# Order of ScalarE's work in an attention stop: exponentials ahead of the issue of the probability loads

### Which function is being tuned?

```python
s = jnp.einsum('brnqhd,brnkhd->brnhqk', qs, kb) * (HEAD_DIM ** -0.5)
s = jnp.where(valid, s, -jnp.inf)
m = jnp.max(s, axis=-1, keepdims=True)
e = jnp.exp(s - m)
l = jnp.sum(e, axis=-1, keepdims=True)
o = jnp.einsum('brnhqk,brnkhd->brnqhd', e / l, vb)
lse = (m + jnp.log(l))[..., 0]
```

### What was edited?

In a stop ScalarE did, in this order: the loads of the preceding stop's probabilities, the exponentials of this stop, the taking of the attended results. Now the exponentials come first, then the loads, then the taking. The stores of the row statistics, which are part of `exp_block` in the last block of a unit, move with the exponentials. The semaphores and counts are the same.

```diff
         def attention_stop(l, parts):
             for unit, i in parts:
-                if 1 <= i <= stops_of(unit):
-                    fetch_probs(l, unit, i - 1)
-            for unit, i in parts:
                 if i < stops_of(unit):
                     for j in blocks_of(unit, i):
                         exp_block(l, unit, j)
+            for unit, i in parts:
+                if 1 <= i <= stops_of(unit):
+                    fetch_probs(l, unit, i - 1)
             for unit, i in parts:
                 if i >= 2:
                     for j in blocks_of(unit, i - 2):
                         take_attended(l, unit, j)
```

### Where does the old version spend its time?

The page is one execution under the profiler, slowest core; times in us unless marked ns, Lnnn a source line. Parts: engine busy times, 40 slices in busy tenths (PEclk is TensorE's granted clock), DMA queues, the critical chain, the costliest instruction groups (busy, mean ns, idle before and its releaser), DMA issues.

```text
span 3060.2 us, 39370 instructions
## 1 busy us (share of the span) xinstructions
PE 2993.5 (98%) x14012; PEld 2413.4 (79%) x14012; DVE 2112.7 (69%) x2868; ACT 1027.7 (34%) x1879; POOL 1948.8 (64%) x1630
## 2 busy tenths in 40 slices
PE   8999899999999999988999999999999999999999
PEld 7777788888888887766788888888888777788887
DVE  6657495556888865665575557889769988797223
ACT  4122253333444420222343333444431345302102
POOL 5632358888999557422458888998545544486574
PEclk9999999999999999999999999999999999999999
DMA  5555435446444322646244446554211100111112
GB/s 167 158 136 160 116 100 165 151 152 248 154 152 165 81 87 75 165 120 195 63 135 152 152 158 231 156 152 156 57 45 49 29 27 28 32 47 50 45 62 83
DMA packets 462609, 356.21 MB, mean 116 GB/s; under 512 B 136784, under 2 KB 390736, under 8 KB 460880
## 3 DMA queue, kind: packets, MB, share of 16 engines
q1 hardware_dynamic: 333216, 222.34, 24.2%
q10 hardware_dynamic: 129200, 131.37, 13.5%
HBM read 250.55 MB, written 99.94 MB: 115 GB/s over the span
## 4 chain that ended last, share of the span: by engine, by line
PE 54%; DVE 2%; DMA 1%; ACTq 1%; ACT 1%; issue 1%; SPq 0%; DVEq 0%
PE ring L1588 9%; PE ring L1590 8%; PE ring L1589 8%; PE ring L1833 2%; PE ring L1834 2%; PE ring L1832 2%; PE ring L1865 2%; PE ring L1866 2%; PE ring L1867 2%; PE aux L1588 2%; PE aux L1589 1%; PE aux L1590 1%; PE aux L1979 1%; PE aux L1952 1%; DMA probs_scratch<-probs 1%; PE aux L1865 1%
## 5 line engine op out<-in xcount | busy, mean ns | idle before, releaser
L1295 POOL TENSOR_TENSOR w_hi<-w_raw,ones_r 128x512 fp32r<-128x512 f32 (+3 forms) x296 | 329.1, 1112 | 610.1 <-PE ring L1590 536.8
L1298 POOL TENSOR_TENSOR w_lo<-w_raw,w_hi 128x512 fp32r<-128x512 f32 (+3 forms) x296 | 378.0, 1277 | 23.2
L1588 PE MATMUL ring<-Q_hi,w_hi 128*128 128x512 f32 x752 | 300.1, 399 | 0.0
L1590 PE MATMUL ring<-Q_hi,w_lo 128*128 128x512 f32 x752 | 293.3, 390 | 0.0
L1589 PE MATMUL ring<-Q_lo,w_hi 128*128 128x512 f32 x752 | 293.0, 390 | 0.0
L1588 PE MATMUL ring<-P_hi,w_hi 128*128 128x512 f32 x656 | 267.5, 408 | 1.8 <-DVE P_lo L2711 1.2
L1589 PE MATMUL ring<-P_lo,w_hi 128*128 128x512 f32 x656 | 256.9, 392 | 0.0
L1590 PE MATMUL ring<-P_hi,w_lo 128*128 128x512 f32 x656 | 256.6, 391 | 0.0
L3217 DVE SCALAR_TENSOR_TENSOR conv_out<-conv_in,taps,conv_out 128x1021 f32<-128x1021 f32 (+29 forms) x120 | 187.9, 1612 | 0.2
L1588 PEld LDWEIGHTS ring<-Q_hi,w_hi 128*128 128x128 f32 x752 | 141.1, 188 | 53.9 <-issue 26.3
L1590 PEld LDWEIGHTS ring<-Q_hi,w_lo 128*128 128x128 f32 x752 | 141.2, 188 | 30.2
(11 more groups left out here) (488 smaller groups left out, 8501.8 us busy)
## 6 DMA issues: line engine op xcount, KB each, us to landing
hid_scratch<-stages SPq DMA_DIRECT2D x196, 256.0 KB, 2.1
w_raw<-in_w_in SPq DMA_DIRECT2D x84, 512.0 KB, 3.9
w_raw<-in_w_down SPq DMA_DIRECT2D x64, 512.0 KB, 3.8
p_slot<-hid_scratch ACTq DMA_DIRECT2D x50, 512.0 KB, 4.7
q_slot<-hid_scratch ACTq DMA_DIRECT2D x48, 512.0 KB, 4.6
probs_scratch<-probs ACTq DMA_DIRECT2D x40, 512.0 KB, 3.2
probs_t<-probs_scratch ACTq DMA_DIRECT2D x160, 128.0 KB, 3.0
w_raw<-in_w_up SPq DMA_DIRECT2D x36, 512.0 KB, 4.6
```

The lines of the kernel that those rows point to most:

```text
L1295: g.tensor_tensor(w_hi[:, slot, ks], w_raw[:, slot, ks], one.broadcast_to([P, width, P]), ALU.mult).then_inc(w_hi_ready, 1)
L1298: g.tensor_tensor(w_lo[:, slot, ks], w_raw[:, slot, ks], w_hi[:, slot, ks].bitcast(F32), ALU.subtract).then_inc(w_ready, 1)
L1588: t.matmul(o, wh, xh, start=first, stop=False)
L1590: return t.matmul(o, wl, xh, start=False, stop=last)
```

### What were the times without the change?

| | |
|---|---|
| median of three runs | 3061.46 us (3058.57 to 3062.06) |
| profiled execution | 3061.96 us, span 3060.2 us |
| TensorE (PE) busy | 2993.5 us, 98% |
| VectorE (DVE) busy | 2112.7 us, 69% |
| ScalarE (ACT) busy | 1027.7 us, 34% |
| GpSimd (POOL) busy | 1948.8 us, 64% |
| exponentials (L2231) | 192, from 86.0 to 1456.8 us of the span |

### Did it help?

Run time went up by 0.65%.

| | before | after |
|---|---|---|
| median | 3061.76 us (3058.57 to 3062.07, four runs) | 3082.78 us (3081.9 to 3083.39, four runs) |
| ratio to before | | 1.0065, 95% interval 1.0051 to 1.0079 |
| profiled execution, span | 3061.96 us, 3060.2 us | 3082.99 us, 3081.3 us |
| TensorE busy | 2993.5 us | 3000.7 us |

The change costs 21.0 us.

A forecast was written before the change was run, and what follows sets the result against it. TensorE, busy 98% of the span, was taken to bound the attention stretches. The sum 3 + 3.4 + 6 - 2.8, about +9.5 us, gave 3071 us; the prediction was 3070 us, between 3058 and 3080.

The forecast's parts named there:

- Slower, by loads that start later: Probability loads, needed by TensorE at the next stop, wait for this stop's scores; slower by over 0.2%, chance 0.60.
- the last stop with scores: Statistics stores also precede the loads, which serve at 332.9 against TensorE's start at 329.82: 3.1 us, 6 us both layers.
- The stop that the sum left out: Last stop of unit 4: no price of its own, taken at 0 to 0.5 us lost like the ordinary stops.
- the ordinary stops: Exponentials end about 5 us after TensorE's start, about where loads start already: 0 to 0.5 us lost each, 3 us in all.
- the first stop of unit 2: Eight exponentials end at 176.3, loads serve at 180.7 against TensorE's start at 179.04: 1.7 us a layer, 3.4 us.
- the strongest way to the other side: Stores up to 3 us sooner halve the 21.0 us of load waits: about 3051 us; faster by over 0.2%, chance 0.12.
- The gain at the 7.5 us wait for a taken result: TensorE's single wait before attended-value products shortens by eight exponentials of 0.34 us: 2.8 us gained.

### Why was the prediction right in its direction and wrong in its size?

The main cause: the stores of the row statistics moved ahead of the probability loads together with the exponentials. They wait until the exponentials have finished, which the loads need not, and the loads went behind them; the harm is largest where another queue reloads 3 MB at the same time. With these stores put behind the loads, and everything else of the change kept, the kernel took 3058.64 us, 0.9980 of the kernel before (0.9967 to 0.9993), where the change as made takes 1.0065 of it (1.0051 to 1.0079).

A layer's attention has six units, 0 to 5, each with four stops that have scores, units 2 and 5 with two. In what follows, the interval of a stop is the time from TensorE's start of the attended products in it to that in the next stop.

**Slower, by loads that start later: right.** The prediction said that TensorE is the bound and that the loads, which it needs at the next stop, would come too late. Its waits for them went from 21.0 us to 42.8 us.

**Where the loss would be: half right.** It named the last stop with scores of each layer, for the statistics stores, and priced it at 3.1 us a layer. The new order in that stop alone gave a ratio of 1.0034 (1.0021 to 1.0047), about 10 us for both layers instead of 6; in the whole change its interval grew by 6.0 and 6.1 us. The start of the loads was foreseen well (forecast 9.0 us after TensorE's start, measured 9.7 us: 328.03 to 337.72). What failed is the price from issue to use: 4.4 us, taken from a stop early in the attention, where the measured one was 6.7 us (337.72 to 344.42); and the clock falls in a long wait, told below. With the stores behind the loads, these start 7.1 us after TensorE's start and serve in 4.2 us:

```profile
328.32 0.32 ACTq L2261 DMA_DIRECT2D probs_t<-probs_scratch  x1
```

(timeline of the kernel with the statistics behind the loads; TensorE started at 321.23 and again at 332.55). A weight load of 320 KB was issued at 337.22 in the changed kernel, half a microsecond before the slow loads, and 3.5 us behind them in the other one; how much of the slower landing is that load's and how much the small packets' in front was not separated.

**The stop that the sum left out, the step that failed most.** The last stop of unit 4 costs more than any other: its interval grew from 12.14 to 19.66 us and from 13.65 to 19.65 us. The prediction counted it among the ordinary stops, at 0 to 0.5 us each, on the ground that the exponentials end about where the loads start already, 5 us after TensorE's start. Here the loads had started 1.1 us after it (294.80 to 295.91), and with the change they start 5.7 us after it (295.21 to 300.87). It too has a statistics store, and the loads behind it start at 300.87, where they start at 298.34 with the store behind them; SyncE's reload of 3 MB of the residual comes at 301.33. The prediction read only TensorE's and ScalarE's rows and did not ask what the other queue sends there. The DMA rows of the changed kernel from 300 to 305 us (40 slices; q10 is ScalarE's queue; last in the issue rows, median us to landing) show small packets in that queue: 1153 packets for 0.12 MB. In the last 3.5 us of the window all queues together move some 47 GB/s on average, with the DMA engines about half busy, after 260 to 400 GB/s in its first microsecond.

```profile
DMA  7999999975459888531713949709398061234395
GB/s 266 401 344 352 352 340 324 262 221 156 127 108 67 66 62 29 15 14 17 57 41 74 123 25 41 16 0 33 25 25 33 8 57 25 41 41 33 49 131 156
DMA packets 1857, 0.57 MB, mean 114 GB/s; under 512 B 1092, under 2 KB 1827, under 8 KB 1857
...
q10 hardware_dynamic: 1153, 0.12, 38.9%
...
probs_t<-probs_scratch ACTq DMA_DIRECT2D x4, 128.0 KB, 9.3
...
stats_scratch<-row_stat ACTq DMA_DIRECT2D x1, 16.0 KB, 4.0
```

With the stores behind the loads, the same queue in the five microseconds from 299 moves four times the bytes in fewer packets, and the loads land in half the time:

```profile
q10 hardware_dynamic: 982, 0.53, 62.3%
...
probs_t<-probs_scratch ACTq DMA_DIRECT2D x3, 128.0 KB, 4.6
```

The Trainium skill, "DMA: Bandwidth & Descriptors", section "Queues, rings and completion order", says that each DMA engine takes the descriptors of one ring in ring order; by that rule the loads stand behind the store's packets, and the rows above agree: the store, issued first, lands after 4.0 us and the loads after 9.3 us. The same page's section "Specifications" asks for transfers of 512 B or more for line rate; 1092 of the 1857 packets in that window are under 512 B.

Neither the store nor the reload is enough alone. With the reload held back until the loads had landed, the wait behind this stop fell from 7.45 to 0.51 us although the store stayed in front (and moved to the next stop's loads, 7.70 us); with the store behind the loads there was none although the reload stayed. The two are parts of one cause, and the store, with the wait that it carries, is the part that the change moved. How much of its harm is the later start (2.5 us) and how much its packets in the queue was not separated.

**The first stop of unit 5, between the two expensive ones.** Its interval got no longer in the sum of both layers (26.3 us against 28.0), but the new order gave away a gain there: with the old order put back in this stop alone, the interval was 10.4 and 10.3 us instead of 13.2 and 13.1. Its loads were then issued at 317.32 and landed after 4.0 us, as the reload ran out (the last of its six parts landed at about 320.7).

**The ordinary stops: wrong in sign.** The prediction charged them 3 us, and the first stop of unit 2, with its eight exponentials, another 1.7 us in each layer. With the new order everywhere but in the last three stops with scores of a layer, the kernel was faster, 0.9981 (0.9972 to 0.9991), about 6 us. In the traces the gain lies in the two middle stops of unit 4: their intervals are 41.7 us in the sum of both layers before the change and 35.4 us after it, and 35.4 us as well in the run just named; the other ordinary stops give 3.1 us of that back. Before the change the first of them issues the store of the preceding probabilities 1.3 us after TensorE's start at 272.83 and the loads 6.6 us after it, and TensorE then waits 2.63 us for them,

```profile
274.14 0.34 ACTq L2250 DMA_DIRECT2D probs_scratch<-probs  x1
...
279.44 2.17 ACTq L2259 DMA_DIRECT2D probs_t<-probs_scratch  x4
```

and after it 0.9 us ahead of TensorE's start at 277.47 and 4.2 us behind it, and there is no wait:

```profile
276.57 0.34 ACTq L2250 DMA_DIRECT2D probs_scratch<-probs  x1
...
281.63 0.51 ACTq L2259 DMA_DIRECT2D probs_t<-probs_scratch  x1
```

The prediction had this as the strongest way to the other side: earlier exponentials, and so earlier stores and shorter waits for the loads. The rows fit it, but no run isolated it. ScalarE hardly waits any more in front of an exponential for a landing or an issue; its idle time before the exponentials, in the trace before the change,

```profile
ACT aux L2231 <- issue: 129.4, 14, 17.8
DVE probs L2798 <- ACT ring L2231: 51.9, 23, 8.6
```

is, in the trace after it, 15.8 us of issue, and VectorE waits 12.4 us for exponentials before it turns them (the groups of both lines); but ScalarE's own waits for VectorE's row maxima, in front of the same exponentials, grew from 171.7 to 249.4 us:

```profile
  issue: 15.8, 2
...
  ACT ring L2231: 12.4, 12
```

In the first stop of unit 2 the loads start 6.3 us after TensorE's start (169.76 to 176.09), not the 7.6 us that the prediction took from the end of the old exponentials, since the last exponential ends 7.6 us after it as before, and the issue of the loads goes ahead of it: the interval grew by 0.4 and 0.3 us, not 1.7. The second stop of unit 2, which also has eight exponentials and which the prediction did not charge, grew by 1.3 and 0.7 us.

**The gain at the 7.5 us wait for a taken result** was priced at 2.8 us. That wait is gone, and its interval is 2.4 us shorter. That the number is near is luck in part: with the new order in the last stop of unit 4 alone, and so the old one in this stop, the wait was gone too, where TensorE started the stop after a wait of 7.8 us; and in the kernel with the statistics behind the loads, where there is no wait in front of this stop, the interval is 14.35 us, 1.2 us shorter than before the change, with 6.32 us of waiting for the loads in place of the other.

**The sum beside the traces.** The intervals from the first attended products of each layer on, in us, both layers together:

| part | forecast | after less before |
|---|---|---|
| ordinary stops without the next line | +3 | -3.2 |
| last stop of unit 4 | in the line above | +13.5 |
| both stops of unit 2 | +3.4 | +2.6 |
| first stop of unit 5 | -2.8 | -1.8 |
| last stop with scores | +6 | +12.1 |
| the stop behind it | 0 | +0.6 |
| all the rest | 0 | -2.8 |
| sum (the parts are rounded) | about +9.5 | +21.1 |

The rest is nearly all in the stretch between the two layers' attention, which is 883.8 to 886.6 us long in the eight traces whatever the order, so its 2.8 us cannot be put down to the change. The total was missed by the last stop of unit 4 above all, then by the last stop with scores, with 6 us too little for the landing price and the start; the ordinary stops missed the other way.

**The clock, left out of the sum.** TensorE is busy 7.2 us longer for the same products. After each of the four waits of over 7 us it runs at half speed for some microseconds. By stretches of the changed kernel (length, then TensorE busy and the other engines, granted clock, DMA share, GB/s):

```profile
314.80:319.80 5.00, 4.93 (x31) 4.14 (x32) 1.10 (x8) 0.00 (x0) 0.00 (x0) 0.50 0.89 338
```

The granted clock is 0.50, 1.2 of 2.4 GHz, after 7.45 us in which TensorE did nothing, and its products stand 0.43 us apart instead of 0.23; the clock is 0.50 as well in the first 3.6 us behind the other three. Of the 21.1 us of span, 7.2 us are busy time and 13.9 us are idle time (80.6 against 66.7 us). The Trainium skill, "TensorE: Matmul & The Clock Gate", Part 1, has these two levels and says that the clock falls when TensorE is idle; the row agrees.

### What carries over to other kernels?

When a piece of work is moved ahead of another, list all that it carries along: here the small stores at the end of a function (16 KB for a unit), harmless behind the loads, made the kernel some 0.85% longer in front of them (1.0065 against 0.9980 of the kernel before). In a queue that feeds the bottleneck, issue the loads that it waits for before stores that nobody waits for, above all before stores with small packets and with a semaphore on fresh results. And price a transfer in the stop where it runs: 4.4 us in a quiet stretch was 14.0 us behind a store of small packets and beside a 3 MB reload, so read the other queue's issues of that stretch before taking a landing time from elsewhere.

### What was not expected of the hardware?

A DMA issue in ScalarE's program does not wait for the activations ahead of it: in the kernel with the statistics behind the loads the first issue is at 298.34 and the last exponential starts at 298.74; the same shows at 328.32 and 329.28. So loads behind exponentials are late only by what the last exponential's operand takes to come, and a semaphore on a finished activation in between takes that overlap away.
